# Branch heads produced with tokens on partitions in a one-core attention and gated-recurrence block

## The chip, the core and the metric

The kernel runs on one core of a Trainium2 chip. A core has five engines that run their own instruction streams side by side and wait for each other by semaphores: TensorE (matrix products, into PSUM), VectorE, ScalarE, GpSimd (unused here) and SyncE, which issues the DMAs. The time is the device time of the core in microseconds; lower is better.

## The reference

One layer on 256 tokens of width 4096. `proj = rmsnorm(x) @ w_in` gives ten pieces; all is float32.

```
a  = window_sink_attention(qa, ka, va, sinks) * silu(za)     # 16 heads of 128, 4 key heads, band of two 64-token chunks
ob = hgrn2_chunkwise(qb, fb, ib, lower_bounds)               # 16 heads of 128, gated linear recurrence
ob = ob * rsqrt(mean(ob * ob over the head) + eps) * hgrn_norm_gain
b  = ob * silu(zb)
y  = sigmoid(ga) * (a @ w_up_attn) + sigmoid(gb) * (b @ w_up_hgrn)
out = rmsnorm(x + y @ w_out) * final_norm_gain
```

In the attention, `p = exp(scores - m)` is divided by its row's sum (the sink included) before it meets the values.

## The kernel before

**Steps.** All large products are made of steps. One step takes 128 rows of a weight block of 512 columns. Weights and activations are held as two float32r parts, `hi` and `lo`, so a step is six matmuls (three for each 128-token tile, lines 399 to 401 in `step_r`), each with 128 tokens as the stationary and 512 weight columns as the moving operand; the result lies in PSUM (`acc`) with tokens on partitions. There are 1856 steps.

**What a step needs.** SyncE loads raw weights. ScalarE rounds them to `w_hi` (line 596, `round_step`), VectorE subtracts to get `w_lo` (line 856, `rest_step`), TensorE waits for `lo_ready`. `w_hi` and `w_lo` have four buffers: ScalarE may start step k when TensorE has finished step k-4. So ScalarE and VectorE are at most some three steps ahead of TensorE.

**Side work.** Each engine's program is written out by hand as a loop over steps k. After its part of step k, an engine does what stands at position k: TensorE after the matmuls of step k, ScalarE after rounding `w_hi` of step k, VectorE after `w_lo` of step k. The number of positions between a TensorE operation and the engine that waits for it is therefore fixed by the code. Where ScalarE waits at position k, the rounding for step k+1 is behind that wait.

**Order of the stages.** Four groups of the recurrence's projections (f, q, i, z; 32 steps each, four heads a group); the side work of a group's four heads runs beside the next group's steps, one head for each 32 steps (`hgrn_side`). Keys and values follow, beside the last group's heads. Then the attention's projections (qa, za) in four groups; the heads of a group run beside the next group's steps, one for each 16 steps (`attn_side`), the last four beside the first merge block (`merge(..., True)`). Then eight blocks of gates and up-projections and the output projection.

**A projection's way into a head.** f, q, z, k and qa are scaled from `acc` by ScalarE (`stage`, line 601), turned by TensorE in eight 128x128 transposes (`turn`, line 411) and copied out of PSUM again by ScalarE (line 621 and others), so that channels are on partitions. i and v stay with tokens on partitions.

**The recurrence head's end.** At position 22 TensorE makes the head's output in `outp` with channels on partitions (lines 441 to 443: stationary operands are the copied values `iv`, moving ones the weights `at_m` and `cross`). At 24 ScalarE squares it and TensorE multiplies the squares by a matrix of 1/128 (line 447), which gives the mean on all partitions. At 26 ScalarE takes the root, at 27 and 28 VectorE inverts it (128x128 each), at 25 and 29 VectorE multiplies by gain, z and the inverse, and at 31 `b_hi` and `b_lo` are written.

**The attention head.** TensorE makes the scores at 1, VectorE masks at 3 and takes maxima at 4, ScalarE the exponentials at 5, VectorE the inverse sums at 6 and the normalised probabilities at 7. TensorE transposes these at 8, ScalarE copies them at 10, TensorE multiplies with the copied values `vw` at 11, VectorE gates at 13, ScalarE writes `a_hi` at 14 and VectorE `a_lo` at 15.

Of the kernel before, what the change touches and what calls it, by code (L numbers as in the profile page):

```python
# [30 lines left out]
P = 128  # L31
# [7 lines left out]
SEQ = 256  # L39
# [76 lines left out]
def build(nc, x, norm_gain, w_in, attn_sinks, lb_logits, hgrn_norm_gain, w_up_attn, w_up_hgrn,  # L116
          w_out, final_norm_gain, tables, out):
    ctx = ExitStack()
    with ctx:
# [51 lines left out]
        iv, q = at(q, "iv", [P, TT, HD])  # L171
        osq, q = at(q, "osq", [P, SEQ])
        rs, q = at(q, "rs", [P, SEQ])
        bb1, q = at(q, "bb1", [P, SEQ])
        bb2, q = at(q, "bb2", [P, SEQ])
# [18 lines left out]
        vw, q = at(q, "vw", [P, TT, HD])  # L194
        aa, q = at(q, "aa", [P, SEQ])
# [35 lines left out]
        dec_args, dec_done, dec_mul, iv_done = sem("dec_args"), sem("dec_done"), sem("dec_mul"), sem("iv_done")  # L231
        levels_done, cross_done, cross_copied = sem("levels_done"), sem("cross_done"), sem("cross_copied")
        ends_used, masked, att_done = sem("ends_used"), sem("masked"), sem("att_done")
        ho_done, osq_done, mean_done, root_done, rs_done = sem("ho_done"), sem("osq_done"), sem("mean_done"), sem("root_done"), sem("rs_done")
        bb1_done, bb2_done, b_hi_done, b_lo_done = sem("bb1_done"), sem("bb2_done"), sem("b_hi_done"), sem("b_lo_done")
        qvw_done, score_done, s_masked, mx_done, negm_done = sem("qvw_done"), sem("score_done"), sem("s_masked"), sem("mx_done"), sem("negm_done")
        unseen_zero = sem("unseen_zero")
        p_exp, den_done, rden_done, p_norm = sem("p_exp"), sem("den_done"), sem("rden_done"), sem("p_norm")
        p_tr, pt_copied, pv_done, aa_done, a_hi_done, a_lo_done = sem("p_tr"), sem("pt_copied"), sem("pv_done"), sem("aa_done"), sem("a_hi_done"), sem("a_lo_done")
# [134 lines left out]
        def _(pe):  # L374
# [48 lines left out]
            def hgrn_side(k, hd):  # L423
# [25 lines left out]

            def attn_side(k, hd, g):  # L450

                if k == 1:
                    pe.wait_ge(qvw_done, hd(1))
# [9 lines left out]
                if k == 11:  # L463
                    pe.wait_ge(pt_copied, hd(1))
                    nc.tensor.matmul(outp[:, 0:P], vw[:, 0, :], p_t[:, 0, :], start=True, stop=True)
                    nc.tensor.matmul(outp[:, P:SEQ], vw[:, 0, :], p_t[:, 1, :], start=True, stop=False)
                    nc.tensor.matmul(outp[:, P:SEQ], vw[:, 1, :], p_t[:, 2, :], start=False, stop=True).then_inc(pv_done, 1)
# [19 lines left out]
            def hgrn_group(n, g, hd, nt, side):  # L487
# [3 lines left out]
                for b in range(4):  # L491
                    free = before[b] if side or b >= 2 else None
                    for k in range(KT):
# [4 lines left out]
                        if k == 16 and (side or b) and b < 3:  # L498

                            turn((b - 1) % 2, turn_h, nt(b))  # L500
                        if side:
                            hgrn_side(k, lambda i, b=b: hd(b + i))
# [6 lines left out]
            hgrn_group(count(0), 0, None, count(0), False)  # L509
            with hinted(pe, GROUPS) as g:  # L510
                hgrn_group(count(0, 4 * KT, g), g, count(-GH, GH, g), count(0, 3, g), True)
# [5 lines left out]
            for b in range(4):  # L517
                for k in range(KT):
# [3 lines left out]
                    if k == 16 and b != 2:  # L522
                        turn((b - 1) % 2, turn_h, 3 * GROUPS + {0: 0, 1: 1, 3: 2}[b])
                    hgrn_side(k, lambda i, b=b: (GROUPS - 1) * GH + b + i)
# [12 lines left out]

            with hinted(pe, GROUPS) as g:
                attn_blocks(count(N_KV, 2 * KT, g), count(-GH, GH, g), g - 1, count(3 * GROUPS, 2, g))
# [11 lines left out]
            def merge(n, j, side):  # L551
                before = [(qa_copied, GROUPS), (silu_done, 3 * GROUPS)] if side else [(ya_done, j), (yb_part, j)]
                for k in range(2 * KT):
                    step_r(n, k, k // KT, h_hi, h_lo, k % KT, k % KT == KT - 1, before[k // KT])
                    if side and k == 7:
                        turn(1, turn_a, 5 * GROUPS + 1)
# [32 lines left out]
        def _(act):  # L589
# [19 lines left out]
            def hgrn_epilogue(b, par, n_end, slot):  # L609

                if b == 2:
                    act.wait_ge(pe_done, n_end)
                    scaled(rows(slot + 2), par, ACT.Copy).then_inc(i_copied, 1)
                else:
                    stage(turn_h, par, n_end, ACT.Sigmoid if b == 0 else ACT.Silu)

            def hgrn_turned(b, par, n_turned, slot):

                if b != 2:
# [3 lines left out]
            def hgrn_side(k, hd, groups, slot, b):  # L623

                if k == 11:
                    if b == 0:
                        act.wait_ge(i_copied, groups)
                    nc.scalar.activation(iv[:, :, :], rows(slot + 2)[:, :, b * HD:(b + 1) * HD], ACT.Copy).then_inc(iv_done, 1)
# [16 lines left out]
                if k == 31:  # L645
                    act.wait_ge(bb2_done, hd(1))
                    nc.scalar.activation(b_hi[:, bass.ds(hd(0), 1), :].rearrange("p one t -> p (one t)"), bb2[:, :], ACT.Copy
                                         ).then_inc(b_hi_done, 1)

            def attn_side(k, hd):  # L650
# [8 lines left out]
                if k == 10:  # L659
                    act.wait_ge(p_tr, hd(1))  # L660
                    nc.scalar.activation(p_t[:, :, :], mis[:, 0:3 * P].rearrange("p (i t) -> p i t", i=3), ACT.Copy).then_inc(pt_copied, 1)
                if k == 14:
                    act.wait_ge(aa_done, hd(1))
                    nc.scalar.activation(a_hi[:, bass.ds(hd(0), 1), :].rearrange("p one t -> p (one t)"), aa[:, :], ACT.Copy
                                         ).then_inc(a_hi_done, 1)

            def attn_load(k, g, qslot, b):

                if k == 0:
                    act.wait_ge(qa_copied, g + 1)  # L670
                    act.wait_ge(kv_copied, 2)
                    nc.scalar.activation(qw[:, :], heads(qslot)[:, b, :], ACT.Copy, scale=SCALE)
                    nc.scalar.activation(vw[:, :, :], v_att[:, :, bass.ds(g * HD, HD)], ACT.Copy).then_inc(qvw_done, 1)
# [62 lines left out]
            with hinted(act, GROUPS) as g:  # L736
                hgrn_group(count(0, 4 * KT, g), count(-GH, GH, g), g, count(0, 3, g), (g % 2) * 4, ((g + 1) % 2) * 4, True)
# [3 lines left out]
            for b in range(4):  # L741
                for k in range(KT):
# [11 lines left out]
                    if k == 21:  # L754
                        if b == 0:
                            hgrn_turned(3, 1, 3 * GROUPS, last_set)
                        elif b == 1:
                            act.wait_ge(turned, 3 * GROUPS + 1)
                            nc.scalar.activation(k_att[:, :, :], acc[:, 0, :].rearrange("p (h t) -> p h t", h=GH), ACT.Copy).then_inc(kv_copied, 1)
                        elif b == 3:  # L760
                            act.wait_ge(turned, 3 * GROUPS + 2)
# [3 lines left out]
            with hinted(act, GROUPS) as g:  # L765
                n = count(N_KV, 2 * KT, g)
                nt = count(3 * GROUPS, 2, g)
                hd = count(-GH, GH, g)
                for b in range(2):
                    for k in range(KT):  # L770
# [3 lines left out]
                        if k == 7:  # L774
                            stage(turn_a, (b - 1) % 2, n(b * KT), ACT.Copy if b else ACT.Silu)
# [442 lines left out]
```

## Time and profile before

| | before |
|---|---|
| median of 3 runs | 2707.37 us (2707.24 to 2707.83) |
| the profiled execution | 2707.25 us |
| its span | 2704.7 us |
| TensorE matmuls busy | 2672.3 us (99%) |
| VectorE busy | 1609.3 us (59%) |
| ScalarE busy | 1452.1 us (54%) |

Matmuls overlap, and each is shown with a duration of about 0.39 us, more than the distance between two starts. So distances are taken between starts. Times of a view are microseconds from the span's start. An "x8" folds consecutive operations of one line; what stands in brackets is the idle time of the engine ahead of the operation, and what ended it.

### The profile page before, as it was taken

How to read it: one execution, taken by the hardware profiler on the slowest of the kernel's cores; microseconds unless marked ns; L12 is line 12 of the kernel's file. 1: busy time of each engine (PE TensorE's matmuls, PEld its weight loads, DVE VectorE, ACT ScalarE, POOL GpSimd, SP SyncE). 2: the span in 40 equal slices, each digit the busy share in tenths (PEclk: the TensorE clock that was granted, in tenths of full speed). 3: DMA queues.
4: the chain of work that ended last, by engine and by line, in shares of the span. 5: the costliest groups of instructions: out<-in, count | busy, mean ns of one | idle time of the engine just before them, and what ended most of it. 6: DMA issues, size and time to landing. Idle time of an engine off the chain costs nothing.

```text
span 2704.7 us, 39969 instructions
## 1 busy us (share of the span) xinstructions
PE 2672.3 (99%) x12249; PEld 2219.0 (82%) x12249; DVE 1609.3 (59%) x3037; ACT 1452.1 (54%) x2418; POOL 0.2 (0%) x4
## 2 busy tenths in 40 slices
PE   8999999999999999999999999999999999999997
PEld 7888888888888888888888888888888888888886
DVE  6457777777777765555555555555555555655554
ACT  6556565565565555555654444444444444554444
POOL 0000000000000000000000000000000000000000
PEclk9999999999999999999999999999999999999999
DMA  7665555565555556656666666666666666666665
GB/s 238 193 187 171 162 175 168 163 179 163 164 178 157 175 168 178 178 171 180 177 189 192 194 188 192 193 190 191 193 192 189 194 188 194 203 215 204 215 213 182
DMA packets 258914, 503.06 MB, mean 186 GB/s; under 512 B 15552, under 2 KB 15760, under 8 KB 258832
## 3 DMA queue, kind: packets, MB, share of 16 engines
q1 hardware_dynamic: 258608, 502.02, 61.6%
q8 instruction: 41, 0.67, 0.1%
q14 instruction: 41, 0.34, 0.0%
q10 hardware_dynamic: 224, 0.03, 0.0%
HBM read 497.80 MB, written 4.19 MB: 186 GB/s over the span
## 4 chain that ended last, share of the span: by engine, by line
PE 95%; DVE 2%; issue 1%; DMA 0%; ACT 0%; SPq 0%; DVEq 0%; ACTq 0%
PE acc L399 30%; PE acc L401 30%; PE acc L400 30%; PE lev L419 1%; DVE lev_m L927 1%; DVE w_lo L856 1%; PE acc L411 1%; DVE at_m L934 1%; PE lev L421 0%; DMA x_in<-in_x_dram 0%; PE lev L547 0%; PE mis L447 0%; PE mis L432 0%; PE lev L456 0%; PE mis L461 0%
## 5 line engine op out<-in xcount | busy, mean ns | idle before, releaser
L856 DVE TENSOR_TENSOR w_lo<-raw,w_hi 128x512 fp32r<-128x512 f32 x1856 | 1260.7, 689 | 918.7 <-ACT w_hi L596 918.3
L596 ACT ACTIVATE w_hi<-raw 128x512 fp32r<-128x512 f32 x1856 | 1146.9, 630 | 1027.6 <-PE acc L401 1012.3
L399 PE MATMUL acc<-w_hi,h_hi 128*128 128x512 f32 x3200 | 1267.3, 396 | 7.2 <-DVE w_lo L856 6.4
L401 PE MATMUL acc<-w_lo,h_hi 128*128 128x512 f32 x3200 | 1247.9, 390 | 0.0
L400 PE MATMUL acc<-w_hi,h_lo 128*128 128x512 f32 x3200 | 1246.4, 390 | 0.0
L399 PEld LDWEIGHTS acc<-w_hi,h_hi 128*128 128x128 f32 x3200 | 601.4, 188 | 136.2 <-DVE w_lo L856 14.9
L401 PEld LDWEIGHTS acc<-w_lo,h_hi 128*128 128x128 f32 x3200 | 600.9, 188 | 127.8
L400 PEld LDWEIGHTS acc<-w_hi,h_lo 128*128 128x128 f32 x3200 | 601.5, 188 | 120.3
L399 PE MATMUL acc<-w_hi,a_hi 128*128 128x512 f32 x256 | 99.6, 389 | 0.0
L400 PE MATMUL acc<-w_hi,a_lo 128*128 128x512 f32 x256 | 99.6, 389 | 0.0
L401 PE MATMUL acc<-w_lo,a_hi 128*128 128x512 f32 x256 | 99.6, 389 | 0.0
L399 PE MATMUL acc<-w_hi,b_hi 128*128 128x512 f32 x256 | 99.6, 389 | 0.0
L400 PE MATMUL acc<-w_hi,b_lo 128*128 128x512 f32 x256 | 99.6, 389 | 0.0
L401 PE MATMUL acc<-w_lo,b_hi 128*128 128x512 f32 x256 | 99.6, 389 | 0.0
L934 DVE TENSOR_REDUCE at_m<-lev_m 128x128 f32<-128x1024 f32 x32 | 63.8, 1993 | 0.0
L927 DVE TENSOR_TENSOR lev_m<-mis,tab 128x64 f32<-128x64 f32 x32 | 7.2, 225 | 89.1 <-PE lev L421 89.1
L399 PEld LDWEIGHTS acc<-w_hi,b_hi 128*128 128x128 f32 x256 | 48.1, 188 | 10.0
L399 PEld LDWEIGHTS acc<-w_hi,a_hi 128*128 128x128 f32 x256 | 48.1, 188 | 10.0
L400 PEld LDWEIGHTS acc<-w_hi,a_lo 128*128 128x128 f32 x256 | 48.1, 188 | 10.0
L400 PEld LDWEIGHTS acc<-w_hi,b_lo 128*128 128x128 f32 x256 | 48.1, 188 | 10.0
L401 PEld LDWEIGHTS acc<-w_lo,a_hi 128*128 128x128 f32 x256 | 48.1, 188 | 9.9
L401 PEld LDWEIGHTS acc<-w_lo,b_hi 128*128 128x128 f32 x256 | 48.1, 188 | 9.9
(156 smaller groups left out, 1067.8 us busy)
## 6 DMA issues: line engine op xcount, KB each, us to landing
raw<-in_w_in_dram SPq DMA_DIRECT2D x672, 512.0 KB, 3.7
raw<-in_w_out_dram SPq DMA_DIRECT2D x128, 512.0 KB, 3.9
raw<-in_w_up_attn_dram SPq DMA_DIRECT2D x64, 512.0 KB, 3.6
raw<-in_w_up_hgrn_dram SPq DMA_DIRECT2D x64, 512.0 KB, 3.6
xr<-in_x_dram SPq DMA_DIRECT2D x8, 512.0 KB, 4.6
out_dram<-xr SPq DMA_DIRECT2D x6, 512.0 KB, 4.8
x_in<-in_x_dram SPq DMA_DIRECT2D x2, 1024.0 KB, 10.7
fgain<-in_final_norm_gain_dram SPq DMA_DIRECT2D x8, 256.0 KB, 5.9
```

What stands on the lines that cost most here:

```text
L399: nc.tensor.matmul(o, l_hi[:, kt, tok], w_hi[:, s, :], start=kt == 0, stop=False)
L400: nc.tensor.matmul(o, l_lo[:, kt, tok], w_hi[:, s, :], start=False, stop=False)
L401: m = nc.tensor.matmul(o, l_hi[:, kt, tok], w_lo[:, s, :], start=False, stop=last)
L411: m = nc.tensor.transpose(acc[:, par, c * SEQ + t * P:c * SEQ + (t + 1) * P], rows_sb[:, t, c * P:(c + 1) * P], ident)
L419: nc.tensor.matmul(level_scores(t, i), decay[:, i - 1, tok], late_half(decay[:, i - 1, tok], i), start=True, stop=True)
L596: nc.scalar.activation(w_hi[:, k % RING, :], raw[:, (k // 2) % RING, k % 2, :], ACT.Copy).then_inc(hi_ready, 1)
L856: nc.vector.tensor_tensor(w_lo[:, k % RING, :], raw[:, (k // 2) % RING, k % 2, :], w_hi[:, k % RING, :].bitcast(F32), ALU.subtract).then_i ...
L927: nc.vector.tensor_tensor(late_half(lev_m[:, i, :], i), level_scores(t, i), own, ALU.mult)
L934: nc.vector.tensor_reduce(at_m[:, t, :], lev_m[:, :, :].rearrange("p l t -> p t l"), AX_X, ALU.add).then_inc(att_done, 1)
```

## The change

Both products of a head's output swap their operands, so the outputs have tokens on partitions, the same way round as the projections. The values `iv` and `vw` are read where they lie; their copies go. z is no longer turned: ScalarE writes its silu straight to its place. In the recurrence, ScalarE squares with a sum over each row (scale 128^-1/2, two operations of 128 columns, `accum_out`) and takes the root of two columns at position 24, VectorE inverts two columns at 25 and multiplies by the inverse and z at 26 (`bb`, two operations); TensorE turns `bb` with two transposes at 28, ScalarE writes `b_hi` with the gain at 30, VectorE `b_lo` at 31. The mean product goes. In the attention, the probabilities are not normalised: TensorE transposes the exponentials at 7, ScalarE copies at 8, the product with the values is at 10, VectorE multiplies by the inverse sum and z at 11 (`aa`, two operations), TensorE turns `aa` at 13, ScalarE writes `a_hi` from PSUM at 14 and VectorE `a_lo` at 15.

```diff
@@ TensorE, hgrn_side
-                    pe.wait_ge(iv_done, hd(1))
+                    pe.wait_ge(i_copied, groups)
...
-                    nc.tensor.matmul(outp[:, 0:P], iv[:, 0, :], at_m[:, 0, :], start=True, stop=True)
-                    nc.tensor.matmul(outp[:, P:SEQ], iv[:, 1, :], at_m[:, 1, :], start=True, stop=False)
-                    m = nc.tensor.matmul(outp[:, P:SEQ], iv[:, 0, :], cross[:, :], start=False, stop=True)
+                    iv = rows(slot + 2)[:, :, b * HD:(b + 1) * HD]
+                    nc.tensor.matmul(outp[:, 0:P], at_m[:, 0, :], iv[:, 0, :], start=True, stop=True)
+                    nc.tensor.matmul(outp[:, P:SEQ], at_m[:, 1, :], iv[:, 1, :], start=True, stop=False)
+                    m = nc.tensor.matmul(outp[:, P:SEQ], cross[:, :], iv[:, 0, :], start=False, stop=True)
...
-                if k == 24:
-                    pe.wait_ge(osq_done, hd(1))
-                    nc.tensor.matmul(mis[:, 0:SEQ], tab[:, T_MEAN:T_MEAN + P], osq[:, :],
-                                     start=True, stop=True).then_inc(mean_done, 1)
+                if k == 28:
+                    pe.wait_ge(bb_done, hd(1))
+                    for t in range(TT):
+                        m = nc.tensor.transpose(mis[:, t * P:(t + 1) * P], bb[:, t, :], ident)
+                    m.then_inc(bb_tr, 1)
@@ TensorE, attn_side
-                if k == 8:
+                if k == 7:
                     pe.wait_ge(unseen_zero, 1)
-                    pe.wait_ge(p_norm, hd(1))
+                    pe.wait_ge(p_exp, hd(1))
...
-                if k == 11:
+                if k == 10:
                     pe.wait_ge(pt_copied, hd(1))
...
+                if k == 13:
+                    pe.wait_ge(aa_done, hd(1))
+                    for t in range(TT):
+                        m = nc.tensor.transpose(lev[:, 512 + t * P:512 + (t + 1) * P], aa[:, t, :], ident)
+                    m.then_inc(aa_tr, 1)
@@ TensorE, turns
-                        if k == 16 and (side or b) and b < 3:
+                        if k == 16 and b in (1, 2):
...
-                        if k == 7:
-
-                            turn((b - 1) % 2, turn_a, nt(b + 1))
+                        if k == 7 and b == 1:
+
+                            turn(0, turn_a, nt(1))
@@ ScalarE, hgrn_epilogue and hgrn_side
+                elif b == 3:
+                    act.wait_ge(pe_done, n_end)
+                    scaled(rows(slot + 3), par, ACT.Silu).then_inc(silu_done, 1)
...
-                    nc.scalar.activation(osq[:, :], outp[:, 0:SEQ], ACT.Square).then_inc(osq_done, 1)
-                if k == 26:
-                    act.wait_ge(mean_done, hd(1))
-                    nc.scalar.activation(rs[:, :], mis[:, 0:SEQ], ACT.Sqrt, bias=eps_t[:, :]).then_inc(root_done, 1)
...
+                    for t in range(TT):
+                        m = nc.scalar.activation(osq[:, t, :], outp[:, t * P:(t + 1) * P], ACT.Square, scale=SCALE,
+                                                 accum_out=msq[:, t:t + 1])
+                    m.then_inc(osq_done, 1)
+                    act.wait_ge(osq_done, hd(1))
+                    nc.scalar.activation(rs[:, 0:TT], msq[:, 0:TT], ACT.Sqrt, bias=eps_t[:, :]).then_inc(root_done, 1)
+                if k == 30:
+                    act.wait_ge(bb_tr, hd(1))
...
@@ ScalarE, attn_side
-                if k == 10:
+                if k == 8:
                     act.wait_ge(p_tr, hd(1))
...
                 if k == 14:
-                    act.wait_ge(aa_done, hd(1))
...
+                    act.wait_ge(aa_tr, hd(1))
...
@@ VectorE, attn_side
-                if k == 7:
+                if k == 11:
                     dve.wait_ge(rden_done, hd(1))
-                    nc.vector.tensor_scalar(s_sb[:, cuts[0]], s_sb[:, cuts[0]], rden[:, 0:1], None, ALU.mult)
-                    nc.vector.tensor_scalar(s_sb[:, cuts[1]], s_sb[:, cuts[1]], rden[:, 1:2], None, ALU.mult).then_inc(p_norm, 1)
-                if k == 13:
                     dve.wait_ge(pv_done, hd(1))
                     dve.wait_ge(silu_done, z_count)
-                    nc.vector.tensor_tensor(aa[:, :], outp[:, 0:SEQ], heads(zslot)[:, b, :], ALU.mult).then_inc(aa_done, 1)
+                    for t in range(TT):
+                        m = nc.vector.scalar_tensor_tensor(aa[:, t, :], outp[:, t * P:(t + 1) * P], rden[:, t:t + 1],
+                                                           rows(zslot)[:, t, b * HD:(b + 1) * HD], ALU.mult, ALU.mult)
+                    m.then_inc(aa_done, 1)
```

Three places of the programs show what moved. The first is ScalarE beside a recurrence head, from the rounding of step 24 on; `ho_done` is the values product, `mean_done` the mean product, `osq_done` the squares. Before:

```order
L596 ACTIVATE w_hi<-raw 128x512 [waits pe_done]
L641 ACTIVATE osq<-outp 128x256 [waits ho_done]
L595 REGISTER_ALU
L596 ACTIVATE w_hi<-raw 128x512 [waits pe_done]
L595 REGISTER_ALU [waits w_landed1]
L596 ACTIVATE w_hi<-raw 128x512 [waits pe_done]
L644 ACT_TABLE_LOAD
L644 ACTIVATE rs<-mis,eps_t 128x256 [waits mean_done]
```

And after:

```order
L601 ACTIVATE w_hi<-raw 128x512 [waits pe_done]
L646 ACTIVATE osq,msq<-outp 128x128 [waits ho_done]
L646 ACTIVATE osq,msq<-outp 128x128
L650 ACT_TABLE_LOAD
L650 ACTIVATE rs<-msq,eps_t 128x2 [waits osq_done]
L600 REGISTER_ALU
L601 ACTIVATE w_hi<-raw 128x512 [waits pe_done]
```

The table load and the root now stand ahead of the roundings for steps 25 and 26.

The second place is ScalarE beside the third attention head of the first merge block, where the sigmoid of the first gate (`proj<-acc,small`) stands too; `p_tr` are the transposed probabilities. Before:

```order
L601 ACT_TABLE_LOAD
L601 ACTIVATE proj<-acc,small 128x512 [waits pe_done]
L601 ACTIVATE proj<-acc,small 128x512
L596 ACTIVATE w_hi<-raw 128x512 [waits pe_done]
L596 ACTIVATE w_hi<-raw 128x512 [waits pe_done,w_landed1]
L661 ACTIVATE p_t<-mis 128x384 [waits p_tr]
L596 ACTIVATE w_hi<-raw 128x512 [waits pe_done]
```

And after:

```order
L601 ACTIVATE w_hi<-raw 128x512 [waits pe_done,w_landed0]
L667 ACTIVATE p_t<-mis 128x384 [waits p_tr]
L606 ACT_TABLE_LOAD
L606 ACTIVATE proj<-acc,small 128x512 [waits pe_done]
L606 ACTIVATE proj<-acc,small 128x512
L601 ACTIVATE w_hi<-raw 128x512 [waits pe_done]
```

The copy moved two roundings up, and in this one head the sigmoid now stands behind it. In the other heads there is no sigmoid at that place.

The third is TensorE beside an attention head, from the product with the values on, with the step's first matmuls alone between (before):

```order
L465 MATMUL outp<-p_t,vw 128x128 [waits pt_copied]
L466 MATMUL outp<-p_t,vw 128x128
L467 MATMUL outp<-p_t,vw 128x128
L399 MATMUL acc<-w_hi,h_hi 128x512 [waits lo_ready]
...
L399 MATMUL acc<-w_hi,h_hi 128x512 [waits lo_ready]
```

And after:

```order
L467 MATMUL outp<-v_att,p_t 128x128 [waits kv_copied,pt_copied]
L468 MATMUL outp<-v_att,p_t 128x128
L469 MATMUL outp<-v_att,p_t 128x128
L397 MATMUL acc<-w_hi,h_hi 128x512 [waits lo_ready]
...
L473 MATMUL lev<-tab,aa 128x128 [waits aa_done]
L473 MATMUL lev<-tab,aa 128x128
L397 MATMUL acc<-w_hi,h_hi 128x512 [waits lo_ready]
```

The two transposes of `aa` came in, and TensorE waits there for VectorE.

## Rows read from the trace of the kernel before

**Rows 1.** The page, busy time by engine and two of the costliest groups.

```profile
PE 2672.3 (99%) x12249; PEld 2219.0 (82%) x12249; DVE 1609.3 (59%) x3037; ACT 1452.1 (54%) x2418; POOL 0.2 (0%) x4
...
L856 DVE TENSOR_TENSOR w_lo<-raw,w_hi 128x512 fp32r<-128x512 f32 x1856 | 1260.7, 689 | 918.7 <-ACT w_hi L596 918.3
L596 ACT ACTIVATE w_hi<-raw 128x512 fp32r<-128x512 f32 x1856 | 1146.9, 630 | 1027.6 <-PE acc L401 1012.3
```

**Rows 2.** Waits of TensorE: us in total, times, longest us.

```profile
PE acc L399 <- DVE w_lo L856: 6.4, 21, 0.3
```

**Rows 3.** Groups of TensorE by line and shape, whole span.

```profile
L411 PE MATMUL acc<-tab,turn_h 128*128 128x128 f32 x112 | 14.5, 272 | 0.0
L447 PE MATMUL mis<-osq,tab 128*128 128x256 f32 x32 | 9.5, 377 | 0.0
```

**Rows 4.** The chain that ended last: start us, us, engine, tile, line.

```profile
820.53 0.87 PE acc L411 x8
...
835.12 0.43 PE mis L447 x2
```

**Rows 5.** Timeline of all engines, 829 to 831: start us, us, engine, line.

```profile
829.10 0.39 PE L400 MATMUL acc<-w_hi,h_lo 128*128 128x512 f32 x1
829.30 1.88 DVE L856 TENSOR_TENSOR w_lo<-raw,w_hi 128x512 fp32r<-128x512 f32 x3
829.33 0.39 PE L401 MATMUL acc<-w_lo,h_hi 128*128 128x512 f32 x1
830.03 0.50 PE L399 MATMUL acc<-w_hi,h_hi 128*128 128x512 f32 x1 [0.31 <-DVE w_lo L856]
830.37 0.40 PE L400 MATMUL acc<-w_hi,h_lo 128*128 128x512 f32 x1
```

**Rows 6.** Timeline of TensorE, 371 to 375, a group's fourth head.

```profile
372.60 0.39 PE L401 MATMUL acc<-w_lo,h_hi 128*128 128x512 f32 x1
373.28 0.50 PE L399 MATMUL acc<-w_hi,h_hi 128*128 128x512 f32 x1 [0.29 <-DVE w_lo L856]
```

**Rows 7.** Timeline of all engines, 831.2 to 835.5, a recurrence head's end.

```profile
831.96 0.39 PE L443 MATMUL outp<-cross,iv 128*128 128x128 f32 x2
...
832.39 0.38 ACT L641 ACTIVATE osq<-outp 128x256 f32<-128x256 f32 x1 [3.30 <-PE outp L443]
...
834.96 0.59 PE L447 MATMUL mis<-osq,tab 128*128 128x256 f32 x2
```

**Rows 8.** Timeline of ScalarE, 1095 to 1100, exponentials with sums, table load.

```profile
1095.21 0.41 ACT L656 ACTIVATE s_sb<-s_sb,negm 128x128 f32<-128x128 f32 x1 [1.95 <-DVE negm L968]
1095.52 0.19 ACT L656 ACTIVATION_READ_ACCUMULATOR s_sb<-s_sb,negm 128x1 f32 x1
1095.62 0.44 ACT L656 ACTIVATE s_sb<-s_sb,negm 128x192 f32<-128x192 f32 x1
...
1096.06 0.28 ACT L658 ACTIVATE esink<-negm,sink 128x2 f32<-128x2 f32 x1
1096.24 1.14 ACT L596 ACTIVATE w_hi<-raw 128x512 fp32r<-128x512 f32 x2
1097.40 1.28 ACT L601 ACT_TABLE_LOAD   x1
1098.69 1.27 ACT L601 ACTIVATE turn_a<-acc,small 128x512 f32<-128x512 f32 x2
```

**Rows 9.** Timeline of TensorE, 1126 to 1134, an attention head.

```profile
1126.86 0.49 PE L461 MATMUL mis<-tab,s_sb 128*128 128x128 f32 x3
...
1128.58 0.39 PE L399 MATMUL acc<-w_hi,h_hi 128*128 128x512 f32 x1
...
1131.75 0.39 PE L467 MATMUL outp<-p_t,vw 128*128 128x128 f32 x2
```

**Rows 10.** Timeline of ScalarE, the same stretch.

```profile
1127.39 0.49 ACT L661 ACTIVATE p_t<-mis 128x384 f32<-128x384 f32 x1 [2.42 <-PE mis L461]
...
1132.85 0.42 ACT L664 ACTIVATE a_hi<-aa 128x256 f32 x1 [2.07 <-DVE aa L982]
```

**Rows 11.** Timeline of VectorE, the same stretch.

```profile
1128.43 1.90 DVE L856 TENSOR_TENSOR w_lo<-raw,w_hi 128x512 fp32r<-128x512 f32 x3 [2.73 <-ACT w_hi L596]
...
1132.29 0.42 DVE L982 TENSOR_TENSOR aa<-outp,proj 128x256 f32<-128x256 f32 x1 [1.96 <-PE outp L467]
1132.63 0.68 DVE L856 TENSOR_TENSOR w_lo<-raw,w_hi 128x512 fp32r<-128x512 f32 x1
```

More of the change, by code:

```diff
@@ L170, in build @@
         cross, q = at(q, "cross", [P, P])
[L171 to L175, printed above, removed]
+        osq, q = at(q, "osq", [P, TT, HD])
+        msq, q = at(q, "msq", [P, 8])
+        rs, q = at(q, "rs", [P, 8])
+        bb, q = at(q, "bb", [P, TT, HD])
         turn_h, q = at(q, "turn_h", [P, TT, BLK])
@@ L462, in attn_side @@
                     m.then_inc(p_tr, 1)
-                if k == 11:
+                if k == 10:
                     pe.wait_ge(pt_copied, hd(1))
-                    nc.tensor.matmul(outp[:, 0:P], vw[:, 0, :], p_t[:, 0, :], start=True, stop=True)
-                    nc.tensor.matmul(outp[:, P:SEQ], vw[:, 0, :], p_t[:, 1, :], start=True, stop=False)
-                    nc.tensor.matmul(outp[:, P:SEQ], vw[:, 1, :], p_t[:, 2, :], start=False, stop=True).then_inc(pv_done, 1)
+                    pe.wait_ge(kv_copied, 2)
+                    vh = v_att[:, :, bass.ds(g * HD, HD)]
+                    nc.tensor.matmul(outp[:, 0:P], p_t[:, 0, :], vh[:, 0, :], start=True, stop=True)
+                    nc.tensor.matmul(outp[:, P:SEQ], p_t[:, 1, :], vh[:, 0, :], start=True, stop=False)
+                    nc.tensor.matmul(outp[:, P:SEQ], p_t[:, 2, :], vh[:, 1, :], start=False, stop=True).then_inc(pv_done, 1)
+                if k == 13:
[3 more added lines that the diff above has]
+                    m.then_inc(aa_tr, 1)
             pe.wait_ge(vec_in, 48)
@@ L485, in input_pair, with hgrn_group @@
                 m.then_inc(x_tr, 1)
-            def hgrn_group(n, g, hd, nt, side):
+            def hgrn_group(n, g, hd, nt, prev_slot, side):
                 before = [(i_copied, g), (silu_done, g * 2), (sig_f_done, g + 1), (silu_done, g * 2 + 1)]
@@ L521, in _ @@
                     step_r(n, kk, b % 2, h_hi, h_lo, k, k == KT - 1, free)
-                    if k == 16 and b != 2:
-                        turn((b - 1) % 2, turn_h, 3 * GROUPS + {0: 0, 1: 1, 3: 2}[b])
-                    hgrn_side(k, lambda i, b=b: (GROUPS - 1) * GH + b + i)
+                    if k == 16 and b in (1, 3):
+                        turn((b - 1) % 2, turn_h, 2 * GROUPS + {1: 1, 3: 2}[b])
+                    hgrn_side(k, lambda i, b=b: (GROUPS - 1) * GH + b + i, last_set, b, GROUPS)
             def attn_blocks(n, hd, g, nt):
@@ L617, in hgrn_turned @@
             def hgrn_turned(b, par, n_turned, slot):
-                if b != 2:
+                if b < 2:
                     act.wait_ge(turned, n_turned)
@@ L623, in hgrn_side @@
             def hgrn_side(k, hd, groups, slot, b):
[L625 to L628, printed above, removed]
                 if k == 2:
@@ L640, in hgrn_side @@
                     act.wait_ge(ho_done, hd(1))
-                    nc.scalar.activation(osq[:, :], outp[:, 0:SEQ], ACT.Square).then_inc(osq_done, 1)
-                if k == 26:
-                    act.wait_ge(mean_done, hd(1))
-                    nc.scalar.activation(rs[:, :], mis[:, 0:SEQ], ACT.Sqrt, bias=eps_t[:, :]).then_inc(root_done, 1)
[L645 to L648, printed above, removed]
+                    for t in range(TT):
[6 more added lines that the diff above has]
+                    act.wait_ge(bb_tr, hd(1))
+                    nc.scalar.activation(b_hi[:, bass.ds(hd(0), 1), :].rearrange("p one t -> p (one t)"), mis[:, 0:SEQ], ACT.Copy,
+                                         scale=vec[:, bass.ds(hd(64), 1)]).then_inc(b_hi_done, 1)
             def attn_side(k, hd):
@@ L662, in attn_side @@
                 if k == 14:
-                    act.wait_ge(aa_done, hd(1))
-                    nc.scalar.activation(a_hi[:, bass.ds(hd(0), 1), :].rearrange("p one t -> p (one t)"), aa[:, :], ACT.Copy
+                    act.wait_ge(aa_tr, hd(1))
+                    nc.scalar.activation(a_hi[:, bass.ds(hd(0), 1), :].rearrange("p one t -> p (one t)"), lev[:, 512:512 + SEQ], ACT.Copy
                                          ).then_inc(a_hi_done, 1)
@@ L671, in attn_load @@
                     act.wait_ge(kv_copied, 2)
-                    nc.scalar.activation(qw[:, :], heads(qslot)[:, b, :], ACT.Copy, scale=SCALE)
-                    nc.scalar.activation(vw[:, :, :], v_att[:, :, bass.ds(g * HD, HD)], ACT.Copy).then_inc(qvw_done, 1)
+                    nc.scalar.activation(qw[:, :], heads(qslot)[:, b, :], ACT.Copy, scale=SCALE).then_inc(qw_done, 1)
             act.dma_start(vrow[32:64, :], lb_logits.rearrange("a (c p) -> (a c) p", p=P)).then_inc(vec_in, 16)
@@ L773, in _ @@
                         attn_load(k % 16, g - 1, ((g + 1) % 2) * 2, kk // 16)
-                        if k == 7:
-                            stage(turn_a, (b - 1) % 2, n(b * KT), ACT.Copy if b else ACT.Silu)
-                        if k == 12 and b == 0:
+                        if k == 7 and b == 0:
+                            act.wait_ge(pe_done, n(0))
+                            scaled(rows(((g + 1) % 2) * 2 + 1), 1, ACT.Silu).then_inc(silu_done, 1)
+                        if k == 7 and b == 1:
+                            stage(turn_a, 0, n(KT), ACT.Copy)
+                        if k == 12 and b == 1:
                             act.wait_ge(turned, nt(1))
-                            nc.scalar.activation(flat(((g + 1) % 2) * 2 + 1), acc[:, 1, :], ACT.Copy).then_inc(silu_done, 1)
-                        if k == 12 and b == 1:
-                            act.wait_ge(turned, nt(2))
                             nc.scalar.activation(flat((g % 2) * 2), acc[:, 0, :], ACT.Copy).then_inc(qa_copied, 1)
@@ L797, in merge @@
                         if k == 7:
-                            stage(turn_a, 1, n(0), ACT.Silu)
-                        if k == 12:
-                            act.wait_ge(turned, 5 * GROUPS + 1)
-                            nc.scalar.activation(flat(((GROUPS - 1) % 2) * 2 + 1), acc[:, 1, :], ACT.Copy).then_inc(silu_done, 1)
+                            act.wait_ge(pe_done, n(0))
+                            scaled(rows(((GROUPS - 1) % 2) * 2 + 1), 1, ACT.Silu).then_inc(silu_done, 1)
                         attn_side(k % 16, lambda i: h0 + i)
```

67 lines of the change are left out of this document (29 added, 38 removed).

## Prediction

> **What bounds the kernel now.** I read the engine line first: TensorE is busy 99% of a span of 2704.7 us, while VectorE and ScalarE are at 59% and 54% [rows 1]. Then TensorE's waits: on other engines' work during the steps it loses 6.4 us in 21 places, each time on VectorE's `w_lo` [rows 2]. So ScalarE and VectorE have time to spare on average, and a microsecond taken off them is worth nothing unless TensorE waits there; a microsecond taken off TensorE counts in full. And the other way round: whatever delays `w_hi` or `w_lo` beyond TensorE's need costs in full.
>
> The next thing to see is how that need works. A step is six matmuls 0.23 us apart (829.10, 829.33 [rows 5]), some 1.36 us. Before it ScalarE must round its weights (0.63 us) and VectorE take the remainder (0.69 us) [rows 1], both strictly in program order between their side work. If an engine waits at position k for something that TensorE issues behind step k-2, TensorE still has two finished steps of weights to run; if it issues it behind step k-1, it has only one. Call this the cover. In the trace the cover is 2.89 us for two steps behind the values product (832.07, its second half, to 834.96, where step 25 would start without the mean product [rows 7]) and 1.50 us for one step behind three transposes (last one at 1127.08, next but one step at 1128.58 [rows 9]). That exceeding the cover stalls TensorE is in the trace already: the 2.00 us sum over the masked levels lies ahead of a `w_lo` that ends at 829.98, and TensorE starts at 830.03 where 829.56 was due; the next matmul comes 0.34 behind instead of 0.23. That stall costs 0.47 + 0.11 = 0.58 us [rows 5].
>
> **TensorE's own work.** The mean product goes: 16 heads x 0.43 us = 6.9 us off [rows 3, 4]; the row counts 32 since each fp32 product is two passes. The turns of z go: four of the recurrence's fourteen (112 transposes, eight to a turn [rows 3]) and four in attention, 8 x 0.87 = 7.0 us off [rows 4]. Two 128x128 transposes per head come, 32 heads x 2 x 0.87/8 = 7.0 us on. The value products only swap operands of equal size, at nothing, bounded by a few ns of address work per product. Net -6.9 us, within -7.5 to -6. All of it lies on the bounding engine.
>
> **A turn that was cover.** In the recurrence each head's first mask (position 16) leaves VectorE late, and only heads without a turn at step 16 show a stall there (in the first full group the fourth head, at 373.28 [rows 6]; four such heads in the program). The turn hid it in the others. The four first heads of a group lose their turn, so they show that stall too: 4 x 0.56 = +2.2 us (0 to 2.4).
>
> **Recurrence heads, positions 24 to 26.** Before, ScalarE at 24 did one 0.38 us square [rows 7], then two roundings, then loaded the root's table while the mean was still coming. Now all of it stands in one piece behind the values product: two accumulating squares, table load, root, and only then the rounding for step 25. From the last issue of the product at 832.07 the square starts at 832.39. Two accumulating passes take 0.85 us to the start of what follows (1095.21 to 1096.06 [rows 8]); mine are a little shorter, with their last read-out ended before the load about 0.9. Then 1.28 load, 0.2 to the next start after a two-element operation, 0.63 rounding, 0.69 remainder and 0.07 of handing over: 836.16, against a cover that ends at 834.96. With the 0.11 of restart, 1.3 us a head, x 16 = +20.8 us. From below, if both squares cost no more than today's one and everything overlaps, 0.8 (12.5 us); from above, with nothing overlapped (0.41, 0.19, 0.44, 0.19, 0.28), 1.7 (27.5 us). I take the middle, which is what the neighbouring rows give with their overlaps.
>
> In the trace the table load runs 1097.40 to 1098.68 and the next activation starts at 1098.69 [rows 8]. The Trainium skill ("ScalarE: Activation LUTs", What ACT_TABLE_LOAD costs) prices a switch at about 1.28 us plus a drain of about 1.38 us. By the row the term is 20.8 us; by the page each head would lose 1.38 us more. The row shows no drain, and I go by it.
>
> **Attention heads, three places with one step of cover.** (a) The probabilities' transposes move from behind step 8 to behind step 7, ScalarE's copy from position 10 to 8: two steps of cover become one. The chain is in the trace: transposes' last issue 1127.08 [rows 9], copy 1127.39 [rows 10], and the remainder behind the next rounding starts at 1128.43 and ends 0.69 later at 1129.12 [rows 11]. TensorE would go on at 1129.17 where the cover ends at 1128.58: 0.59 + 0.11 = 0.70 us, x 16 = +11.2 us (9.5 to 12).
> (b) `a_hi` waited for VectorE's `aa`, done before TensorE ran short; now it waits at position 14 for transposes behind step 13, one step again. It is 0.42 us where the copy in (a) is 0.49 [rows 10], so 0.07 less, plus up to 0.1 where its address comes from the loop: 0.66 us, x 16 = +10.6 us (8 to 13).
> (c) The gating moves from position 13 (products behind step 11) to 11 (behind step 10), two steps to one. Products' last issue 1131.86 [rows 9], gating 1132.29, remainder 0.34 later [rows 11]. Two half-width operations with three operands were never run here; they cost the rest of VectorE's line between the same 0.34 and 0.8 (two nearly full ones of 0.42 [rows 11]), and I take 0.54. Then 1132.29 + 0.54 + 0.68 + 0.05 = 1133.56, due 1133.36: 0.20 + 0.11, about 0.33 us, as three heads start later, x 16 = +5.3 us (0 to 9).
> (d) One collision: in the first merge block the sigmoid of the first gate stands at position 8 of the third head, so far ahead of the copy, and now right behind it. Its table load and two halves (1.28 + 1.27 [rows 8]) lie between the copy and the next rounding: +2.6 us, once (0 to 2.8).
>
> **At nothing.** The copies of `iv`, `vw` and z, the two long reciprocals, the normalising of probabilities and the mean's wide root go; the engines did them beside step matmuls at places where TensorE waits for nothing [rows 1, 2], so they give nothing back. The new transposes wait on TensorE for `bb` (behind step 28) and `aa` (behind step 13), with the next step queued behind them; VectorE ends both over a step earlier, even with the stalls. ScalarE takes the first at 30, with the rounding for step 31 behind it and two steps of cover: about 2.2 us of chain in 2.86. Without that cover it would be another 0.8 us a head.
>
> **Sum.** -6.9 + 2.2 + 20.8 + 11.2 + 10.6 + 5.3 + 2.6 = +45.8 us. The profiled execution took 2707.25 us, 2.55 outside the span, and the median of three runs is 2707.37, the same. So 2753 us, +1.7%.
>
> **Rivals.**
> - *The table load is not in the way.* If it ran while ScalarE waits for the product, as loads do today ahead of a wait, the recurrence chain is 1.28 us shorter and its stall all but gone: 45.8 - 19 gives 2734 us. For it: today's load at that place is hidden. Against: in the order of the program the load stands behind the squares, and they wait. Chance 0.07.
> - *A faster kernel: one step of cover is enough.* Were the hand-over shorter than I read it, so that copy, rounding and remainder fit in 1.50 us and the recurrence chain in 2.89, TensorE would keep only its saved work: 2707.25 - 6.9 + 2.2 = 2702.6, or 2700.4 without the uncovered masks. It decides at 0.54 us less per attention chain. For it: the waits of before are all of 0.3 us [rows 2]. Against: the chain of (a) is read whole from rows, 2.04 us long. Chance 0.06.
> - *A load in the way costs about twice its row*, because ScalarE has to run empty around it where it stands behind an accumulating pass. 17 loads lie in the way (16 heads and the collision), and 17 x 1.28 more gives 2775 us. For it: no row shows a load directly behind an accumulator's read-out. Against: nothing is lost around the load in rows 8. The drain that the Trainium skill prices ("ScalarE: Activation LUTs", What ACT_TABLE_LOAD costs) would be such a case. Chance 0.03.
> - *Only (a) of the attention chains bites*, (b) and (c) costing their engines less than I read from wider operations: 2753 - 16 gives 2737 us. For it: neither is in the trace as it will stand. Against: (b) would have to be 0.5 us shorter. Chance 0.10.
>
> **How the numbers follow.** The forecast has 0.74, with its own range from its larger bounds not all at one end, 2740 to 2766. To hold 8 in 10 with the two middle rivals in part, the range is 2731 to 2766. A difference of 0.2% (5.4 us) is what can be told from none here; all cases but the second end above it, and of the second one end is faster and one within it. So faster 0.03, same 0.03, slower 0.94.
>
> **What would show it.** No row of a mean product, 64 transposes of z fewer and 64 of heads more; TensorE's waits on `w_lo` up from 6.4 us to about 40, in some 85 places instead of 21; 16 of them about 1.1 us long, shortly behind the values product with a table load in front; in the attention stretch two or three waits a head where there is none. It is wrong if TensorE's waits stay below 15 us, or if attention heads show none.

## The result, and the profile after

| | before | after |
|---|---|---|
| median | 2707.30 us | 2756.06 us |
| ratio | | 1.0181 (95% interval 1.0170 to 1.0191) |
| the profiled execution | 2707.25 us | 2756.05 us |
| its span | 2704.7 us | 2754.0 us |
| TensorE's waits on `w_lo` [rows 2] | 6.4 us in 21 places | 37.8 us in 78 places |

The change makes the kernel 1.8% slower. 2753 us was forecast, in a range from 2731 to 2766. The engine line and TensorE's waits after (the page, and the waits by total, times and longest):

```profile
PE 2688.4 (98%) x12217; PEld 2207.6 (80%) x12217; DVE 1575.5 (57%) x3005; ACT 1430.2 (52%) x2426; POOL 0.2 (0%) x4
```

```profile
PE acc L397 <- DVE w_lo L857: 37.8, 78, 3.0
```

VectorE and ScalarE have less to do than before [rows 1], and yet TensorE waits for them six times as long. (The step's lines are now 397 to 399, `w_hi` is line 601 and `w_lo` line 857.)

TensorE's groups, whole span, by shape, that answer to [rows 3]:

```profile
L409 PE MATMUL acc<-tab,turn_h 128*128 128x128 f32 x80 | 10.4, 272 | 0.0
...
L473 PE MATMUL lev<-tab,aa 128*128 128x128 f32 x32 | 6.1, 271 | 0.0
L447 PE MATMUL mis<-tab,bb 128*128 128x128 f32 x32 | 6.1, 271 | 0.0
...
L409 PE MATMUL acc<-tab,turn_a 128*128 128x128 f32 x24 | 3.1, 272 | 0.0
```

And `turn_a` before (the same view):

```profile
L411 PE MATMUL acc<-tab,turn_a 128*128 128x128 f32 x56 | 7.3, 273 | 0.0
```

The mean product is gone, `turn_h` has 80 transposes for 112 and `turn_a` 24 for 56, and 64 new ones are there.

The end of a recurrence head, timeline of all engines (answers to [rows 7]):

```profile
791.29 0.28 ACT L646 ACTIVATE osq<-outp 128x128 f32<-128x128 f32 x1 [3.36 <-PE outp L442]
...
791.47 0.20 ACT L646 ACTIVATION_READ_ACCUMULATOR osq<-outp 128x1 f32 x1
...
791.56 0.27 ACT L646 ACTIVATE osq<-outp 128x128 f32<-128x128 f32 x1
...
791.72 0.20 ACT L646 ACTIVATION_READ_ACCUMULATOR osq<-outp 128x1 f32 x1
...
791.94 1.28 ACT L650 ACT_TABLE_LOAD   x1
...
793.23 0.30 ACT L650 ACTIVATE rs<-msq,eps_t 128x2 f32<-128x2 f32 x1
...
793.44 2.18 ACT L601 ACTIVATE w_hi<-raw 128x512 fp32r<-128x512 f32 x4
...
793.64 0.39 PE L399 MATMUL acc<-w_lo,h_hi 128*128 128x512 f32 x1
...
794.08 0.69 DVE L857 TENSOR_TENSOR w_lo<-raw,w_hi 128x512 fp32r<-128x512 f32 x1 [4.00 <-ACT w_hi L601]
...
794.83 0.50 PE L397 MATMUL acc<-w_hi,h_hi 128*128 128x512 f32 x1 [0.80 <-DVE w_lo L857]
...
795.16 0.40 PE L398 MATMUL acc<-w_hi,h_lo 128*128 128x512 f32 x1
```

Read it downward: squares, load, root, and only at 793.44 the rounding that TensorE needs. TensorE's last matmul began at 793.64, so the next was due at 793.87; it began at 794.83, and the one behind it 0.10 later than usual.

An attention head, timeline of all engines, the three places (answers to [rows 9 to 11]):

```profile
1047.10 0.49 ACT L667 ACTIVATE p_t<-mis 128x384 f32<-128x384 f32 x1 [3.78 <-PE mis L461]
...
1048.06 0.40 PE L399 MATMUL acc<-w_lo,h_hi 128*128 128x512 f32 x1
...
1048.14 1.89 DVE L857 TENSOR_TENSOR w_lo<-raw,w_hi 128x512 fp32r<-128x512 f32 x3 [3.67 <-ACT w_hi L601]
...
1048.88 0.49 PE L397 MATMUL acc<-w_hi,h_hi 128*128 128x512 f32 x1 [0.43 <-DVE w_lo L857]
...
1052.78 0.61 DVE L977 SCALAR_TENSOR_TENSOR aa<-outp,rden,proj 128x128 f32<-128x128 f32 x2 [2.75 <-issue]
...
1053.31 1.88 DVE L857 TENSOR_TENSOR w_lo<-raw,w_hi 128x512 fp32r<-128x512 f32 x3
...
1053.58 0.40 PE L399 MATMUL acc<-w_lo,h_hi 128*128 128x512 f32 x1
...
1054.05 0.50 PE L397 MATMUL acc<-w_hi,h_hi 128*128 128x512 f32 x1
...
1057.42 0.39 ACT L670 ACTIVATE a_hi<-lev 128x256 f32 x1 [4.83 <-PE lev L473]
...
1058.28 0.40 PE L399 MATMUL acc<-w_lo,h_hi 128*128 128x512 f32 x1
...
1058.35 0.69 DVE L857 TENSOR_TENSOR w_lo<-raw,w_hi 128x512 fp32r<-128x512 f32 x1 [3.16 <-ACT w_hi L601]
...
1059.10 0.50 PE L397 MATMUL acc<-w_hi,h_hi 128*128 128x512 f32 x1 [0.42 <-DVE w_lo L857]
```

At each place a copy or gating stands ahead of the remainder. With 0.23 us as the usual distance, TensorE is 0.59, 0.24 and 0.59 us late. The second has no bracket, since most of it lies within the shown duration of the matmul ahead; only the starts show it.

### The profile page after: what moved, and what is told of

Read it like the earlier page. It is cut to its first block, busy times and chain, and to the rows that moved or that the text cites. A ratio compares the mean times of both kernels' runs of the same rounds, so it can differ in the third digit from the quotient of the medians.

```text
span 2754.0 us, 39926 instructions
## 1 busy us (share of the span) xinstructions
PE 2688.4 (98%) x12217; PEld 2207.6 (80%) x12217; DVE 1575.5 (57%) x3005; ACT 1430.2 (52%) x2426; POOL 0.2 (0%) x4
## 4 chain that ended last, share of the span: by engine, by line
PE 89%; DVE 4%; issue 4%; ACT 2%; DMA 0%; ACTq 0%; DVEq 0%; SPq 0%
PE acc L397 29%; PE acc L399 28%; PE acc L398 28%; DVE w_lo L857 2%; PE lev L417 1%; ACT w_hi L601 1%; DVE lev_m L928 1%; DVE at_m L935 1%; PE lev L419 0%; PE acc L409 0%; ACT osq L646 0%; DMA x_in<-in_x_dram 0%; PE lev L554 0%; PE mis L430 0%; PE mis L461 0%
## 5 line engine op out<-in xcount | busy, mean ns | idle before, releaser
L397 PE MATMUL acc<-w_hi,h_hi 128*128 128x512 f32 x3200 | 1275.1, 398 | 38.4 <-DVE w_lo L857 37.8
```

The costliest lines, as they stand in the source:

```text
L397: nc.tensor.matmul(o, l_hi[:, kt, tok], w_hi[:, s, :], start=kt == 0, stop=False)
```

## The experiments

The ratio is to the kernel before, in runs on the same chip; there its median was 2708.91 us, so medians compare across tables to about 1.6 us. A span is that of the one profiled execution, and the spans of one kernel's executions lie 1 to 6 us apart, so a difference of two spans is good to some 2 us (an estimate); the stalls themselves, read from the starts, are surer.

| run | median us | ratio (95% interval) | span us | waits on `w_lo`: us, places |
|---|---|---|---|---|
| the change | 2756.06 | 1.0181 (1.0170 to 1.0191) | 2754.0 | 37.8, 78 |
| table loaded early | 2739.63 | 1.0113 (1.0098 to 1.0129) | 2737.4 | 26.2, 65 |
| copy of probabilities later | 2741.11 | 1.0121 (1.0105 to 1.0136) | 2738.4 | 29.2, 63 |
| gating and `a_hi` later | 2741.17 | 1.0120 (1.0104 to 1.0135) | 2739.1 | 32.7, 60 |
| sigmoid moved | 2752.89 | 1.0165 (1.0151 to 1.0179) | 2750.6 | 35.8, 79 |
| all covers | 2705.51 | 0.9987 (0.9978 to 0.9996) | 2705.2 | 8.8, 27 |
| covers and later sums | 2693.81 | 0.9943 (0.9929 to 0.9957) | 2690.9 | 3.2, 6 |
| before with later sums | 2698.12 | 0.9962 (0.9949 to 0.9976) | 2695.9 | 0.2, 1 |

The theory: nothing in the change is too slow on average; at four places the work from a TensorE product to the next weights that TensorE needs now takes longer than the finished steps that TensorE still has, and each place costs by itself. The main rival: the engines are simply full there, so that a stall taken away at one place comes back at the next.

**Table loaded early.**

```diff
+                if k == 22:
+                    nc.scalar.activation(small[:, 12:13], eps_t[:, :], ACT.Sqrt)
                 if k == 24:
                     act.wait_ge(ho_done, hd(1))
```

> The changed kernel with one tiny square root (one column, result unused) on ScalarE at position 22 of each recurrence head, so that the root's table is loaded while ScalarE waits for the values product; the load behind the squares falls away. Theory (a cover is exceeded by the length of the chain): the chain from the product to the remainder of step 25 gets 1.28 us shorter than its 1.08 us excess, so the 16 stalls there go whole: about 17.3 us less, 2739 us. Rival (the two accumulating squares and their read-outs are the cost, or ScalarE is simply full around there and the load only moves the wait): the stalls stay or show up at steps 23 to 27 instead, 2750 to 2758 us.

The span fell by 16.6 us. ScalarE does one operation more than in the change, and the head's end now reads (timeline of all engines):

```profile
778.31 0.28 ACT L648 ACTIVATE osq<-outp 128x128 f32<-128x128 f32 x1 [3.36 <-PE outp L442]
...
778.73 0.20 ACT L648 ACTIVATION_READ_ACCUMULATOR osq<-outp 128x1 f32 x1
...
778.97 0.30 ACT L652 ACTIVATE rs<-msq,eps_t 128x2 f32<-128x2 f32 x1
...
779.17 1.14 ACT L601 ACTIVATE w_hi<-raw 128x512 fp32r<-128x512 f32 x2
...
779.82 0.69 DVE L859 TENSOR_TENSOR w_lo<-raw,w_hi 128x512 fp32r<-128x512 f32 x1 [2.71 <-ACT w_hi L601]
```

From the first square to the remainder it takes 1.51 us where it took 2.79 (791.29 to 794.08): the load's 1.28, no more. The remainder ends at 780.51, ahead of step 25, and the 16 stalls there are gone. Neither form of the rival holds here. The fall is short of the expected 17.3 us by about one new wait of 0.56 us at 848.07, in the second head beside keys and values, where ScalarE's rounding began late after 2.96 us of idling (last section).

**Copy of the probabilities later.**

```diff
-                if k == 8:
+                if k == 9:
                     act.wait_ge(p_tr, hd(1))
```

> The changed kernel with ScalarE's copy of the transposed probabilities at position 9 instead of 8, nothing else moved: two steps of cover again, and the sigmoid of the first gate ahead of the copy again. Theory (the position alone costs): 15 stalls of 0.70 us go, and the long one of the third head in the first merge block with what follows it (about 5 us): 15 to 16 us less, 2740 us. Rival (the attention stretch's stalls come from more work between the same two points, so a later copy delays the product with the values, which waits for it at position 10): stalls move to the gating, total within 3 us of 2756.

The span fell by 15.6 us. The product at 10 did not become late: in the head above the copy begins 0.53 us behind the start of the transposes in the change, and 0.52 us here, so its position in ScalarE's program doesn't delay it. The two other attention stalls stayed in every head at their sizes, so they don't depend on this one.

**Gating and a_hi later.**

```diff
-                if k == 14:
+                if k == 15:
                     act.wait_ge(aa_tr, hd(1))
...
-                if k == 11:
+                if k == 12:
                     dve.wait_ge(rden_done, hd(1))
```

> The changed kernel with the gating on VectorE at position 12 instead of 11 and ScalarE's a_hi at 15 instead of 14. Theory: the stalls behind the gating (about 5.9 us in all heads) and behind a_hi (about 10.8 us) go, and the two behind a table load that follows a_hi at a loop's end (1.1 us): 17 to 18 us less, 2738 us. Rival (TensorE's own wait for the gated tile at position 13 takes their place, since the gating now starts a step later): a wait of up to 1 us a head there, so 2745 to 2756 us.

The span fell by 14.9 us, less than the 17 to 18 expected. The stalls in the heads went, and TensorE did not come to wait for the gated tile, but three stalls grew or came at loop ends. One of them (timeline of all engines):

```profile
1104.88 0.39 ACT L670 ACTIVATE a_hi<-lev 128x256 f32 x1 [2.42 <-PE lev L473]
...
1105.40 1.28 ACT L601 ACT_TABLE_LOAD   x1
...
1106.69 0.64 ACT L601 ACTIVATE w_hi<-raw 128x512 fp32r<-128x512 f32 x1
...
1107.36 2.12 DVE L857 TENSOR_TENSOR w_lo<-raw,w_hi 128x512 fp32r<-128x512 f32 x3 [1.51 <-ACT w_hi L601]
...
1108.10 0.50 PE L397 MATMUL acc<-w_hi,h_hi 128*128 128x512 f32 x1 [0.60 <-DVE w_lo L857]
```

At the end of a loop's pass a table is loaded ahead of the first rounding, and `a_hi` at 15 stands directly in front of it. So here the rival has a part: what is moved back is in the way of what comes next. Two of the three are of this kind. The third and longest, 1.43 us at 1309.22, has no load in front; there ScalarE's rounding began late after 2.79 us of idling (last section). The variant with all covers therefore leaves `a_hi` at 14 and moves TensorE's transposes from 13 to 12.

**Sigmoid moved.**

```diff
-                    if k == KT + 8:
+                    if k == KT + 11:
                         act.wait_ge(pe_done, n(KT))
```

> The changed kernel with the sigmoid of the first gate at position 11 of its block's second half instead of 8, in all eight merge blocks, so that it no longer stands right behind the copy of the probabilities in the first block. Theory: the one stall of 3.17 us shrinks to the 0.6 us of the other heads, and the seven matmuls behind it that ran 0.2 us slower each (granted clock 0.5 for 3.4 us) run at full clock: 4.2 us less, about 2752 us, with the granted clock at 1.0 over the whole stretch. Rival (the clock's dip has nothing to do with the stall): the dip stays somewhere in the trace and 2.6 us are gained.

The span fell by 3.4 us, the longest wait from 3.0 to 0.8 us. Over that head alone, from step to step, it is 29.2 to 25.3 us, 3.9 less: near the 4.2 expected, and more than the 2.6 of the rival. The granted clock of the stretch is 1.00; the dip that it had is shown in the last section.

**All covers.**

```diff
+                if k == 22:
+                    nc.scalar.activation(small[:, 12:13], eps_t[:, :], ACT.Sqrt)
...
-                if k == 8:
+                if k == 9:
                     act.wait_ge(p_tr, hd(1))
...
-                if k == 11:
+                if k == 12:
                     dve.wait_ge(rden_done, hd(1))
...
-                if k == 13:
+                if k == 12:
                     pe.wait_ge(aa_done, hd(1))
```

> The changed kernel with two steps of cover at every place again: the early square root at 22, the copy of the probabilities at 9, the gating at 12, and TensorE's transposes of the gated tile at 12 (instead of 13), so that a_hi at 14 has two steps too. Theory (each cover costs by itself, and what is left is TensorE's own work): all the stalls of the changed kernel go but those on the masks and at loop ends, 50 us less: span about 2704, 2706.5 us, within 0.2% of the kernel before. Rival (the side work was lightened, and ScalarE and VectorE being freer should show beside TensorE's 6.9 us): clearly faster than before, 2697 to 2702 us. Second rival (the moves get in each other's way): 2712 us or more.

2705.51 us, 0.13% below the kernel before: of the change's own stalls next to nothing is left. Of the 27 waits still there, 24 are the stalls at the long sum, 16 as before and 8 of the masks; one stands in the kernel before too, and two are late roundings (last section). The first rival fell, as lighter side work gave nothing beside TensorE's, and so did the second.

**Covers and later sums, and the sums alone.** The reordering of the recurrence head (the head's later positions follow by one, not shown; the wait keeps the masks of the second tile behind the first tile's sum):

```diff
-                if k in (17, 21):
+                if k in (18, 22):
 
-                    t = (k - 17) // 4
+                    t = (k - 18) // 4
...
+                    if t == 1:
+                        dve.wait_ge(att_done, hd(0) * 2 + 1)
```

> The kernel with all covers, and in the recurrence head the long sum over the masked levels one position later (18 and 22 instead of 17 and 21), the values product and all that follows it one position later too. Theory (the stalls that both kernels share are the long sum standing one remainder too early): 16 stalls of 0.58 us and 8 of 0.56 go, 13.8 us less than with the covers alone, about 2693 us, faster than both kernels. Rival (VectorE is simply late by 2 us there, and TensorE meets it a step later): the stalls move to steps 19 and 23, 2704 to 2707 us.

> The kernel before the change with the same one move, the long sum at 18 and 22 and the head's rest one position later (root at 27, inverses at 28 and 29, last product at 30). Theory: its 16 stalls of 0.58 us and 4 of 0.56 go, 11.5 us less than before, about 2696 us; so the change with all covers is worth 3 us over it, the rest of TensorE's saved 6.9 us being lost at loop ends. Rival: the mean product and the long inverses then come too late for the next head, 2700 to 2707 us.

2693.81 us with both, 0.57% below the kernel before and the fastest of all; 2698.12 us with the sums alone. TensorE's waits on `w_lo`, with covers and later sums and then for the sums alone in the kernel before:

```profile
PE acc L397 <- DVE w_lo L859: 3.2, 6, 0.8
```

```profile
PE acc L399 <- DVE w_lo L856: 0.2, 1, 0.2
```

The stalls of [rows 5, 6] did not move on, they went: VectorE's 2.00 us sum was one remainder too early in both kernels. With the sums later in both, the change with its covers is 4.3 us faster (0.16%), some six tenths of the 6.9 us that TensorE saves. The rest is about what the waits of 3.2 us still there cost. Three of the six are behind a table load at the end of a loop's pass, two behind a late rounding (last section), and one of 0.2 us is the one that the kernel before has too.

## Why the prediction was right

Terms of the sum beside what the starts in the profile after give, summed over all heads:

| term | forecast us | measured us |
|---|---|---|
| TensorE's own work | -6.9 | -6.9 |
| masks that lost the turn's cover | +2.2 | +2.2 |
| recurrence, squares to rounding | +20.8 | +17.3 |
| (a) copy of probabilities | +11.2 | +10.6 in 15 heads |
| (b) `a_hi` | +10.6 | +10.8 |
| (c) gating | +5.3 | +5.9 |
| (d) collision, with (a) in that head and the slow clock | +2.6 | +4.7 |
| not forecast: loads and exits at loop ends | | +2.2 |
| not explained | | +2.5 |
| sum | +45.8 | +49.3 (span) |

Most of what is not explained is spread thin: some 10,600 distances between step matmuls that no stall touches have a mean of 227.4 ns after and 227.2 before, 2.0 us in all. Why is open.

**TensorE's work.** 7.06 us for the mean product and 7.09 for z's turns went, 7.29 came, counted with the slower first matmul behind each.

**Masks.** The first head of a group now shows the stall that only the fourth had [rows 6], timeline of TensorE after:

```profile
223.77 0.39 PE L399 MATMUL acc<-w_lo,h_hi 128*128 128x512 f32 x1
224.45 0.50 PE L397 MATMUL acc<-w_hi,h_hi 128*128 128x512 f32 x1 [0.29 <-DVE w_lo L857]
```

There are four, 0.56 us each. Taking the long sum's position away (later sums) took these and the old ones.

**Recurrence heads.** Mechanism right, size off: 1.08 us a head for 1.3. From the first square to the load it took 0.65 us, and I had taken 0.9 from the exponentials. A square's read-out starts 0.18 us behind it where an exponential's starts 0.31 behind [rows 8]; the one square over 256 columns, 0.38 us [rows 7], was the nearer row.

The load itself was the right price: the root starts at 793.23, 0.01 us behind the load's end at 793.22, now with an accumulator's read-out directly in front. So the load that costs twice its row, and with it the drain that the Trainium skill prices ("ScalarE: Activation LUTs", What ACT_TABLE_LOAD costs), is not seen in this kernel.

**Attention heads.** (a) and (b) are as worked out. (c) too, and the two half-width operations took 0.53 us to the remainder (1052.78 to 1053.31) where I took 0.54; the stall differs by head: 0.60 us in three heads, 0.35 in nine, and 0.24 in the four beside the merge block, with the restart. The loops take its wait and addresses from registers, but whether that makes the difference is not shown.

**The collision** cost more than its ScalarE time, by the clock (below).

**Rivals.** The load not being in the way, and one step of cover being enough, were both shown false by the early load and the later copies, each of which took its own term away and left the stalls of the others at their sizes. The faster kernel of that rival exists, but only once the positions are moved. That only (a) would bite was wrong by the rows of (b) and (c).

So the forecast was right by mechanism. That it came within 3 us of the time owes something to two errors of opposite sign: 3.5 us too much in the recurrence, and about 7 not seen, of which some 2.5 us remain unexplained.

## What to carry to other kernels

Where engines run hand-ordered programs in lockstep with a busy TensorE, count for each wait how many finished steps TensorE still has, in microseconds, and put beside it the whole chain from that operation to the next operand TensorE needs; an average load of half says nothing. A change that lightens every engine can still lose at the positions, so after such a rewrite move the positions before judging it. A table load can be taken out of a chain by a tiny activation of the same function at a place where the engine waits anyway.

## What the runs showed that was not expected

**The clock after one long wait.** In the collision TensorE stood for 3.0 us (timeline of all engines after):

```profile
1382.75 1.28 ACT L606 ACT_TABLE_LOAD   x1
...
1384.05 1.27 ACT L606 ACTIVATE proj<-acc,small 128x512 f32<-128x512 f32 x2
...
1385.20 2.18 ACT L601 ACTIVATE w_hi<-raw 128x512 fp32r<-128x512 f32 x4
...
1386.61 0.79 PE L397 MATMUL acc<-w_hi,h_hi 128*128 128x512 f32 x1 [3.00 <-DVE w_lo L857]
...
1387.20 0.63 PE L398 MATMUL acc<-w_hi,h_lo 128*128 128x512 f32 x1
...
1387.62 0.63 PE L399 MATMUL acc<-w_lo,h_hi 128*128 128x512 f32 x1
...
1389.33 0.49 PE L397 MATMUL acc<-w_hi,h_hi 128*128 128x512 f32 x1
...
1389.67 0.40 PE L398 MATMUL acc<-w_hi,h_lo 128*128 128x512 f32 x1
```

Busy time by stretch in the same run (us, each engine's busy time and count, then the granted clock):

```profile
1387.00:1389.00 2.00, 2.00 (x6) 1.52 (x6) 0.76 (x2) 0.39 (x1) 0.00 (x0) 0.50 0.49 99
...
1391.00:1396.00 5.00, 5.00 (x26) 3.87 (x26) 2.41 (x5) 0.63 (x1) 0.00 (x0) 1.00 0.31 76
```

Behind the wait the matmuls start 0.43 us apart instead of 0.23, at a granted clock of 0.50 (1.2 GHz of 2.4), until 1389.33; that is some 1.5 us on top of the 3.17 us by which the first of them was late. The waits of 0.8 us in the recurrence heads left the clock at 1.00 (791 to 797), and so did one of 1.55 us at 808.30. The dip stood behind the same 3.0 us wait with the table loaded early (0.63 from 1369.3 to 1372) and with the gating later (0.54 from 1376.5 to 1378), and was gone, at 1.00 throughout the stretch, in both runs in which that wait was gone (copy later, sigmoid moved).

**A load before its wait, or behind it.** In these traces a table load stands in front of its activation and doesn't share that activation's wait. Before the change (timeline of ScalarE):

```profile
833.83 1.28 ACT L644 ACT_TABLE_LOAD   x1
835.59 0.47 ACT L644 ACTIVATE rs<-mis,eps_t 128x256 f32<-128x256 f32 x1 [0.48 <-PE mis L447]
```

The load ran while ScalarE waited for the mean, with 0.48 us of waiting to spare, and was hidden; with the accumulating squares in front of it, it could only start when they were done. Whether 1.28 us is free or on the path was decided by the operation in front of it.

**Roundings that come late.** In four variants ScalarE stands idle for 1.2 to 3.4 us and then rounds four times in a row, and TensorE waits: once with the table early (846.66), once with the gating later (1307.82), and twice each with all covers and with covers and later sums. All lie outside the loops of the kernel. In the traces each of the six roundings begins 1.47 to 1.51 us behind a packet of queue q14, which the page lists as instructions (845.18 and 1306.31 for the first two). That looks as if ScalarE were waiting for its own program there, but no run tests it.
